# An encoder layer on eight cores: second-half copies moved to VectorE, and products of zeros in TensorE's waits

### What is the reference?

```python
def wkv7_scan(r, w, k, v, a_, b_, reverse):
    S0 = jnp.zeros((B, H, N, N), jnp.float32)
    def step(S, inp):
        rt, wt, kt, vt, at, bt = inp
        sa = jnp.einsum('bhij,bhj->bhi', S, at)
        S = S * wt[:, :, None, :] + sa[..., None] * bt[:, :, None, :] + vt[..., None] * kt[:, :, None, :]
        return S, jnp.einsum('bhij,bhj->bhi', S, rt)
    _, y = lax.scan(step, S0, xs, reverse=reverse)

# attention, with rotary q and k
s = jnp.einsum('bqhcd,bkhcd->bhcqk', qb, k)
pr = jax.nn.softmax(s, axis=-1)
amap = pr[:, :, 0] - lam * pr[:, :, 1]
out = jnp.einsum('bhqk,bkhe->bqhe', amap, v)
# output projection, then
x = x + (jax.nn.silu(n2 @ p['w_gate']) * (n2 @ p['w_up'])) @ p['w_down']
```

### What was edited?

A helper issues a bf16 product of zeros with 512 columns. It is put into TensorE's order ahead of each slot's products in the products stage, in the chain's slots (twice in the 15 that only carry the state, a third time in 14 of them), and eight times ahead of the rotations of attention; GpSimd clears the operand. In the chain, VectorE makes the copies of the second half of the heads, ScalarE those of the first. In the operand stage ScalarE's copies of turned values come two items later.

```diff
@@ -169,6 +169,10 @@
     lh, ll = lhsT
     nc.tensor.matmul(out[:, 0:2 * w], lh, both, start=start, stop=False)
     return nc.tensor.matmul(out[:, 0:w], ll, high, start=False, stop=stop)
+
+
+def keep_busy(nc, g, bank):
+    nc.tensor.matmul(bank[:, 0:512], g.blank[:, 0:P], g.blank[:, :], start=True, stop=True)
 
 
 def project(nc, g):
@@ -750,6 +754,8 @@
                     mm(out, g.const("swap"), width(with_sin, i), start=False, stop=True).then_inc(roped, 1)
                 for i in range(NI):
                     square_sums(i)
+                for _n in range(8):
+                    keep_busy(nc, g, turn_ps[:, 0:512])
                 for i in range(NI):
                     rope(i)
 
@@ -1111,6 +1117,7 @@
 
                 @block.gpsimd
                 def _(pool):
+                    nc.gpsimd.memset(g.blank[:, :], 0.0)
                     nc.gpsimd.tensor_copy(k_own[:, :, :], g.k[:, :, own]).then_inc(k_kept, 1)
 
                     nc.gpsimd.memset(g.r_ops[:, :, :, CH:PADDED], 0.0)
@@ -1230,8 +1237,8 @@
                         if i < NI:
                             invert(i)
                             decays(i)
-                            if V_ON_DVE + i < len(PAIRS):
-                                keep_late_v(V_ON_DVE + i)
+                            if V_ON_DVE <= V_ON_DVE + i - 2 < len(PAIRS):
+                                keep_late_v(V_ON_DVE + i - 2)
                         if i:
                             grows(i - 1)
                     nc.scalar.activation(g.total[:, :, :].rearrange("p s f -> p f s"),
@@ -1355,12 +1362,13 @@
                 def _(pe):
                     mm = nc.tensor.matmul
                     for n in range(SLOTS):
-                        pe.wait_ge(a_placed, n + 1)
-                        pe.wait_ge(si_made, n + 1)
                         back = 4 if n < FWD0 else 2
                         if n >= back:
                             pe.wait_ge(masked, 2 * (n - back + 1))
                             pe.wait_ge(bk_copied, n - back + 1)
+                        keep_busy(nc, g, banks(n)[0])
+                        pe.wait_ge(a_placed, n + 1)
+                        pe.wait_ge(si_made, n + 1)
                         for f in range(FT):
                             if n % SC == 0:
                                 pe.wait_ge(a_grown, grown_for(n, f))
@@ -1547,11 +1555,15 @@
                                 last = mm(y1_ps[HALVES[h], f * HD:(f + 1) * HD], g.r_ops[HALVES[h], own, f, :], x(HALVES[h], n, h, f),
                                           start=True, stop=True)
                             last.then_inc(y1_done, 1)
+                    if own < 0:
+                        keep_busy(nc, g, y1_ps)
                     for q in range(2):
                         pe.wait_ge(bst_copied[q], n + 1)
                         for f, h in HEADS_OF[q]:
                             last = mm(u_ps[q][HALVES[h], at(f)], g.tri[HALVES[h], n, f, :], bst[HALVES[h], f, :], start=True, stop=True)
                         last.then_inc(u_done[q], 1)
+                    if own < 0:
+                        keep_busy(nc, g, y1_ps)
                     if n == SLOTS - 1:
 
                         pe.wait_ge(y_added, RSLOTS - 1)
@@ -1566,6 +1578,8 @@
                         for f, h in HEADS_OF[q]:
                             last = mm(s_ps[q][HALVES[h], at(f)], bk[s][:, h, f, :], x(every, n, h, f), start=True, stop=True)
                         last.then_inc(s_done[q], 1)
+                    if own < -1:
+                        keep_busy(nc, g, y1_ps)
                     if own >= 0:
                         if own:
                             pe.wait_ge(y_added, own)
@@ -1594,23 +1608,20 @@
             def _(act):
                 for n in range(SLOTS):
                     own = n - FWD0
-                    for q in range(2):
-                        act.wait_ge(bst_done[q], n + 1)
-                        if n:
-                            act.wait_ge(u_done[q], n)
-                        nc.scalar.copy(bst[:, group[q], :], part_of(bst_ps[q])).then_inc(bst_copied[q], 1)
+                    act.wait_ge(bst_done[0], n + 1)
+                    if n:
+                        act.wait_ge(u_done[0], n)
+                    nc.scalar.copy(bst[:, group[0], :], part_of(bst_ps[0])).then_inc(bst_copied[0], 1)
                     if own >= 0:
                         act.wait_ge(y1_done, 2 * own + 2)
                         if own >= 2:
                             act.wait_ge(y_added, own - 1)
                         nc.scalar.copy(y1[own % 2][:, :, :], kept_of(y1_ps)).then_inc(y1_copied, 1)
-                    for q in range(2):
-                        act.wait_ge(u_done[q], n + 1)
-
-                        act.wait_ge(s_kept[q], n + 1)
-                        for h in range(2):
-                            last = nc.scalar.copy(x(HALVES[h], n, h, group[q]), part_of(u_ps[q])[HALVES[h]])
-                        last.then_inc(u_copied[q], 1)
+                    act.wait_ge(u_done[0], n + 1)
+                    act.wait_ge(s_kept[0], n + 1)
+                    for h in range(2):
+                        last = nc.scalar.copy(x(HALVES[h], n, h, group[0]), part_of(u_ps[0])[HALVES[h]])
+                    last.then_inc(u_copied[0], 1)
                 for f in range(FT):
                     act.wait_ge(joined, f + 1)
                     nc.scalar.copy(y[:, f, :], tail_ps[f][:, 0:OWN]).then_inc(shifted, 1)
@@ -1660,6 +1671,15 @@
                 dve.wait_ge(caps_in, 16)
                 for n in range(SLOTS):
                     own = n - FWD0
+                    dve.wait_ge(bst_done[1], n + 1)
+                    if n:
+                        dve.wait_ge(u_done[1], n)
+                    nc.vector.tensor_copy(bst[:, group[1], :], part_of(bst_ps[1])).then_inc(bst_copied[1], 1)
+                    dve.wait_ge(u_done[1], n + 1)
+                    dve.wait_ge(s_kept[1], n + 1)
+                    for h in range(2):
+                        last = nc.vector.tensor_copy(x(HALVES[h], n, h, group[1]), part_of(u_ps[1])[HALVES[h]])
+                    last.then_inc(u_copied[1], 1)
                     for q in range(2):
                         fs = group[q]
                         to = lambda rows, h: x(rows, n + 1, h, fs)
@@ -1892,6 +1912,7 @@
     with Ctx(nc, "all") as whole:
         g.par, g.small = whole.sb("par", (P, NPAR)), whole.sb("small", (P, NSMALL))
         g.dirsel = whole.sb("dirsel", (P, SLOTS))
+        g.blank = whole.sb("blank", (P, 512), BF16)
         with Ctx(nc, "rwkv") as kept:
             g.hidg = kept.sb("hidg", (P, 2, OWN))
             g.total = kept.sb("total", (P, SLOTS, FT))
```

### Where does the old version spend its time?

The page is one execution under the profiler, slowest core; times in us unless marked ns, Lnnn a source line. Parts: engine busy times, 40 slices in busy tenths (PEclk is TensorE's granted clock), DMA queues, the critical chain, the costliest instruction groups (busy, mean ns, idle before and its releaser), DMA issues. The chain is left out here.

```text
span 906.6 us, 15078 instructions; the slowest of 8 cores (893.3 to 906.6 us)
## 1 busy us (share of the span) xinstructions
PE 752.2 (83%) x5874; PEld 666.7 (74%) x5874; DVE 496.8 (55%) x911; ACT 290.2 (32%) x625; POOL 279.7 (31%) x425
## 2 busy tenths in 40 slices
PE   4979999999999698253857657787888999999998
PEld 3869999999999236153724334586666899999997
DVE  6965959677721254898758899765434341111000
ACT  5430112111111376857754224332333432000000
POOL 0000423233200362783127888641333201111000
PEclk9979999999999696576568766665556999999999
DMA  7411243342421501344452000102567357777771
GB/s 209 133 55 59 68 134 99 99 149 68 134 86 41 161 1 46 76 165 162 159 182 96 23 1 0 70 2 61 171 194 259 104 150 247 225 222 217 201 220 39
DMA packets 41393, 108.52 MB, mean 120 GB/s; under 512 B 5123, under 2 KB 17363, under 8 KB 41078
## 3 DMA queue, kind: packets, MB, share of 16 engines
q1 hardware_dynamic: 32610, 99.61, 35.1%
q10 hardware_dynamic: 8712, 7.95, 2.8%
HBM read 85.68 MB, written 21.86 MB: 119 GB/s over the span
## 5 line engine op out<-in xcount | busy, mean ns | idle before, releaser
L161 PE MATMUL proj_bank_ps<-proj_x_parts,proj_wl 128*128 128x352 f32 x480 | 159.5, 332 | 18.3 <-DVE proj_x_parts L556 12.4
L162 PE MATMUL proj_bank_ps<-proj_x_parts,proj_wh 128*128 128x352 f32 x480 | 158.0, 329 | 0.0
L163 PE MATMUL proj_bank_ps<-proj_x_parts,proj_wh 128*128 128x352 f32 x480 | 157.5, 328 | 0.0
L161 PEld LDWEIGHTS proj_bank_ps<-proj_x_parts,proj_wl 128*128 128x128 f32 x480 | 92.6, 193 | 20.3 <-DVE proj_x_parts L556 12.8
L1835 PE MATMUL ffn_bank_ps<-ffn_n,late_w 128*128 128x174 f32 x704 | 104.5, 310 | 0.0
L1835 PEld LDWEIGHTS ffn_bank_ps<-ffn_n,late_w 128*128 128x128 f32 x704 | 104.2, 189 | 0.0
L162 PEld LDWEIGHTS proj_bank_ps<-proj_x_parts,proj_wh 128*128 128x128 f32 x480 | 92.8, 193 | 0.0
L163 PEld LDWEIGHTS proj_bank_ps<-proj_x_parts,proj_wh 128*128 128x128 f32 x480 | 92.7, 193 | 0.0
L341 ACT CAST proj_wh<-proj_w 128x1024 fp32r<-128x1024 f32 x32 | 33.1, 1047 | 156.0 <-DVE proj_w L444 61.7
L428 POOL TENSOR_TENSOR proj_left<-proj_raw,proj_taps 128x348 f32<-128x348 f32 (+1 forms) x28 | 23.2, 828 | 180.2 <-DVE proj_raw L472 123.4
L1636 POOL TENSOR_TENSOR chain_kept<-early_room,rwkv_total 64x128 f32<-64x128 f32 x84 | 33.2, 396 | 79.8 <-DVE early_room L1692 31.9
(11 more groups left out here) (321 smaller groups left out, 1500.7 us busy)
## 6 DMA issues: line engine op xcount, KB each, us to landing
proj_w<-in_w_in SPq DMA_DIRECT2D x24, 512.0 KB, 3.4
late_w<-in_w_gate SPq DMA_DIRECT2D x22, 512.0 KB, 4.6
late_w<-in_w_up SPq DMA_DIRECT2D x22, 512.0 KB, 4.7
left_scratch<-slot_left SPq DMA_DIRECT2D x21, 512.0 KB, 2.7
early_room<-left_scratch SPq DMA_DIRECT2D x21, 512.0 KB, 4.0
late_w<-in_w_down SPq DMA_DIRECT2D x16, 512.0 KB, 4.3
late_w<-in_w_out SPq DMA_DIRECT2D x8, 512.0 KB, 5.2
prep_k<-in_x SPq DMA_DIRECT2D x6, 528.0 KB, 7.6
```

The source lines that it names most:

```text
L161: nc.tensor.matmul(out, ll, rh, start=start, stop=False)
L162: nc.tensor.matmul(out, lh, rl, start=False, stop=False)
L163: return nc.tensor.matmul(out, lh, rh, start=False, stop=stop)
```

### How long did it take before?

| | |
|---|---|
| time, two runs | 910.35 and 924.25 us, median 917.3 |
| the profiled execution | 908.38 us; span of its slowest core 906.6 us |
| spans of the eight cores | 893.3 to 906.6 us |
| TensorE busy, matmul | 752.2 us, 83% |
| VectorE busy | 496.8 us, 55% |
| ScalarE busy | 290.2 us, 32% |
| GpSimd busy | 279.7 us, 31% |
| mean granted TensorE clock of that core | 0.839 |

### Did it help?

The edit saved 0.58% of the run time.

The changed kernel took 906.27 us (median of 16 executions), the kernel before 910.88 us (median of 15). The ratio is 0.9942, with a 95% interval of 0.9923 to 0.9961: 5.3 us less (910.88 x 0.0058). Executions in which a die was disturbed are left out of every ratio and of every mean over executions.

A forecast was written before the change was run, and what follows sets the result against it. The prediction took the chain to run slot after slot with nothing beside it, so shorter slots shorten the end. Its terms, 8 + 1 + 3.5 + 2 = 14.5 us off 909 us, gave 894.5 us, range 883 to 908.

The forecast's parts named there:

- the one term that held: Operand stage: ScalarE's copies of turned values put off by two items let two items go ahead, 3.5 us off.
- the other 11 of the 14.5 us forecast: Chain and products stage: 8 us from plain slots, 1 us from the chain's own slots, 2 us from the products stage.
- The operand stage: ScalarE waited 7.47 us for the first turned values; two items of about 1.8 us going ahead give 3.5 us.
- The chain: Slots run one after another with nothing beside; 0.6 us over 14 of 15 plain slots, 8 us, plus 1 us for own slots.
- the zero products bring the clock up: Chain: zero products should raise TensorE's half clock early, since little of its time is left open.
- 0.84 us back: Chain's plain slot: three hops from product to copy, 0.73 us at half clock and 0.45 at full, give 0.84 us.
- The zero product ahead of the slot's second product: Chain's plain slot: it stands where the second product starts almost at once, an estimated 0.2 us lost.
- The own slots: Chain: the own slots, where the clock has already risen, give 1 us.
- VectorE's copies would help little: Chain: moving the second half's copies to VectorE helps little, since the first half's hops carry the loop.
- The products stage: Own slots: TensorE busy 4.39 of 5 us at half clock, but VectorE 4.49 too, so only 2 us come back.
- Attention: Zero products ahead of the rotations give under 0.5 us, not counted in the sum.

### Why the prediction had the direction right and the size wrong

The main cause of the measured 5.3 us is the smallest edit, ScalarE's copies of turned values two items later. The kernel before with that edit alone reached a ratio of 0.9939 (0.9913 to 0.9965), the whole change 0.9942 (0.9923 to 0.9961). The rest nearly cancelled out: in the traces the chain gained 2.7 us and the products stage lost 2.0. It need not be exactly nothing. The mean of the eight cores' spans fell by 3.8 us with the edit alone and by 5.7 in the two profiled executions of the whole change (901.9 to 896.2). So the direction came from the one term that held; of the other 11 of the 14.5 us forecast, little net was left, and 906.27 us lies at the slow end of the stated range.

**The operand stage: forecast 3.5 us off, measured 3.4 in the whole change and 2.9 with the edit alone.** ScalarE had waited 3.4 to 7.5 us for the first turned values; with two items moved ahead the stage fell from 84.5 to 81.1 us, mean of the cores. This step held. Cores alike in granted clock show it best: the four at 0.78 to 0.80 averaged 82.4 us before and 79.2 after, the two at 0.70 to 0.71 averaged 86.0 and 82.6.

**The chain: forecast 9 us off, measured 2.7.** This is the step that failed most. The forecast gave each plain slot, one of those that only carry the state, 0.6 us back over 14 of 15.

- That the zero products bring the clock up was right. With them the granted clock rose to 1.00 within about ten microseconds of the chain's start; without any of them it stayed at 0.50 over most of the chain, and the chain took 106.8 instead of 103.2 us. The Trainium skill, on the page "TensorE: Matmul & The Clock Gate", in "What's actually happening", says that the throttled state is the default and that activity releases it. The trace agrees: plain slots that had 0.50 in the kernel before, with waits between TensorE's products, have 1.00 with zero products in those waits.
- A plain slot at full clock was taken to give 0.84 us back, three hops at the 0.28 us that one hop showed. A core of the kernel before that had the full clock took 3.23 us for it, against 3.95 at half: 0.72. The forecast had read the hop at full clock in an own slot (0.45 us); in a plain slot it took 0.49.
- The zero product ahead of the slot's second product was put at 0.2 us. It cost 0.32: the second product began 1.23 us after the first instead of 0.91, and the slot took 3.55 us instead of 3.23. So 0.40 us were left of each plain slot rather than 0.6. Taken out alone, it gave the chain 2.0 us; the slot fell to 3.31 us and not to 3.23, as the next zero product now held up the third product by 0.08 us.
- Two costs were left out of the sum. The first slot took 5.36 us instead of 3.86, of which 1.0 was VectorE's copy behind other work of VectorE (4.37 with all copies on ScalarE). And 12 of 112 slots, the second to the fifteenth on eight cores, in which the clock fell back, took 5.3 to 5.7 us instead of 4.4 to 4.5.
- Not every core was at half clock: two of the eight had the full clock near the chain's start before, and their first fifteen slots took 63 us instead of 65.
- Over the fifteen slots, as a mean of the cores, that comes to about 2.1 us: 14 x 0.40 = 5.6, less 1.5 for the first slot, 1.5 for the falling clock and 0.5 for those two cores. The traces have 2.1 (64.5 to 62.35).
- The own slots were to give 1 us; their clock was mostly up already (0.90 of full speed, mean of the cores, against 0.93 after) and they gave 0.4.
- That VectorE's copies would help little was right: with all copies back on ScalarE the kernel took 906.88 us, a ratio of 0.9943.

**The products stage: forecast 2 us off, measured 2.0 us more.** The forecast expected a faster TensorE to shorten the six own slots, and looked there at TensorE and VectorE alone. These slots took 26.4 us before and after, mean of the cores, from VectorE's first masking there to the stage's end. In the stretch that the forecast read, at half clock, ScalarE was busy 4.66 of 5 us, and in one at full clock after the change 4.88, so a faster TensorE had little to give there. That ScalarE is the limit was read from its busy time; no run tested it.

The 2.0 us were lost in the fifteen slots ahead (45.9 to 47.9 us), and the zero products cost them: without those the whole stage took 70.7 us instead of 74.3. One VectorE multiplication lasted 5.4 to 5.6 us on six of eight cores, until GpSimd's unbroken run of instructions ended, and 1.4 us or less on all eight without the zero products. The Trainium skill, on the page "SBUF — State Buffer", in "Who interferes with whom", says that a VectorE instruction with two inputs in SBUF contends with a GpSimd instruction that reads SBUF. The trace agrees: this instruction reads two tensors in SBUF, GpSimd's instructions read SBUF too, and it ended 0.44 us after GpSimd's run.

How often the long instruction comes is only partly settled. It stood on 15 of 32 cores in the four kernels profiled with zero products in that stage (2 to 6 of 8, though the four are alike up to the chain), and on 3 of 32 in the four without (2 of 8 in the kernel before, 1 of 8 with the later copies alone, none in the other two), one execution each. So the zero products make it commoner, and a single profile says little about a kernel. It is not their whole cost: where it was absent the stage took 72.4 us with zero products (17 cores) and 71.0 without (29), and where it stood 75.5 and 75.1.

**The two costs together.** With the chain's first zero product and all those of the products stage taken out, the kernel took 902.09 us, a ratio of 0.9877 (0.9842 to 0.9912). By the ratios that is 5.9 us more off (910.88 x 0.0065), of the 9.2 that were missing. With those of the products stage alone taken out the ratio was 0.991 (0.9875 to 0.9945), so what the chain's product adds in the time is not shown; in the traces it is 2.0 and 2.2 us of the chain (103.2 to 101.2, and 103.4 to 101.2).

**Attention: forecast under 0.5 us off, open.** It took 162.7 us after against 164.0. No run left out the eight zero products ahead of the rotations alone. Over the kernels with the products stage's zero products it took 162.7 to 164.9 us, and over those without 164.0 to 167.6. So part of what leaving those out gained was paid back there. The cores fall into two groups. From TensorE's first product into `att_turn_ps` other than zeros to the chain's start, 24 of the 64 cores profiled took 112.3 to 112.9 us, and their granted clock from 42 to 32 us before the chain's start was 0.61 to 0.66. On 38 others it was 1.00, and they took 108.2 to 109.3 us; the last two lay between in both. The long group held 6 of 32 cores with the products stage's zero products and 18 of 32 without (12 of 16 where the zero products ahead of the rotations were kept, 6 of 16 with neither). Neither that the clock is the cause nor why the groups differ with those products was tested.

### What carries over to other kernels?

Work that only keeps an engine busy stands in that engine's order. Where the next real instruction is ready before it ends, it costs most of its own length (here 0.24 to 0.32 us of 0.39 at full clock), so look at the instruction behind it, not at the engine's idle share. Before a faster TensorE is credited in a stage, read the busy time of every engine in the same stretch. When a change has several edits, time the smallest alone: here it carried as much as the whole, within the intervals.

### What did the runs show of the hardware?

A VectorE multiplication of 128 x 406 elements took 0.58 us beside an idle GpSimd, 1.32 us where it got in between two of GpSimd's instructions, and 5.4 to 5.6 us where it did not. In one of these last cases the wait lasted over eight more GpSimd instructions. In the traces of both, GpSimd's instructions followed one another without a gap, so what decides whether VectorE gets in is open.

TensorE kept its half clock in a stretch of the chain without zero products, where the profile has it busy 8.17 of 10 us, and had the full clock in a stretch with them, busy 7.88 of 10. The busier stretch had the lower clock; its products also took longer for that, the first of a slot 1.23 us instead of 0.98. So the busy time that the profile shows did not tell the clock's level here.
